# Moving a softmax multiply from VectorE to GpSimd in the neighbourhood attention

**Profile.** The page is one execution under the profiler, slowest core; times in us unless marked ns, Lnnn a source line. Parts: engine busy times, 40 slices in busy tenths (PEclk is TensorE's granted clock), DMA queues, the critical chain, the costliest instruction groups (busy, mean ns, idle before and its releaser), DMA issues.

```text
span 3013.1 us, 45418 instructions
## 1 busy us (share of the span) xinstructions
PE 2833.5 (94%) x18741; PEld 2444.4 (81%) x18741; DVE 1740.7 (58%) x3292; ACT 1272.7 (42%) x2297; POOL 99.9 (3%) x125
## 2 busy tenths in 40 slices
PE   7999988999997969999999998999999999989998
PEld 3578446788876848999989976989999999768998
DVE  1464465545547466677653657676566546476664
ACT  1243444422235454445443433554444434335543
POOL 1000000000003050000000000000000000000000
PEclk9999999999998989999999978999999999699999
DMA  8533333233334224456555421446665544114564
GB/s 275 182 98 99 112 126 109 73 98 98 98 92 100 90 42 142 155 183 170 168 166 169 140 76 37 161 133 175 186 177 167 175 153 146 48 65 154 143 170 122
DMA packets 511517, 397.07 MB, mean 132 GB/s; under 512 B 21848, under 2 KB 487008, under 8 KB 511184
## 3 DMA queue, kind: packets, MB, share of 16 engines
q1 hardware_dynamic: 499808, 385.00, 41.8%
q0 software_dynamic: 2080, 3.53, 1.0%
q10 hardware_dynamic: 9424, 5.64, 0.8%
HBM read 393.08 MB, written 1.05 MB: 131 GB/s over the span
## 4 chain that ended last, share of the span: by engine, by line
PE 84%; DVE 8%; ACT 4%; DMA 1%; issue 1%; ACTq 1%; POOL 1%; SPq 0%; DVEq 0%
PE pv L640 39%; PE pa L640 29%; PE pv L603 9%; PE pa L603 5%; DVE Wl L1583 2%; ACT Wh L1159 2%; PE pa L608 1%; DMA ring<-in_w_mod_dram 1%; ACTq L1336 1%; POOL Pb L2132 0%; ACT Pb L1244 0%; DVE Lb L1720 0%; DVE TMP L1675 0%; DVE HTl L1660 0%; DVE TMP L1653 0%
## 5 line engine op out<-in xcount | busy, mean ns | idle before, releaser
L1583 DVE TENSOR_TENSOR Wl<-ring,Wh 128x1024 fp32r<-128x1024 f32 (+3 forms) x688 | 759.3, 1145 | 376.3 <-ACT Wh L1159 373.8
L1159 ACT ACTIVATE Wh<-ring 128x1024 fp32r<-128x1024 f32 (+3 forms) x688 | 646.9, 990 | 527.1 <-PE pv L640 507.9
L640 PE MATMUL pa<-HTl,Wh 128*128 128x256 f32 (+1 forms) x1648 | 536.4, 326 | 48.7 <-DVE HTl L1660 28.3
L640 PE MATMUL pv<-HTl,Wh 128*128 128x256 f32 (+1 forms) x1872 | 548.1, 293 | 8.5 <-DVE XT L1700 2.2
L640 PE MATMUL pv<-HTh,Wl 128*128 128x256 f32 (+1 forms) x1872 | 538.3, 288 | 0.0
L640 PE MATMUL pv<-HTh,Wh 128*128 128x256 f32 (+1 forms) x1872 | 538.0, 287 | 0.0
L640 PE MATMUL pa<-HTh,Wl 128*128 128x256 f32 (+1 forms) x1648 | 523.9, 318 | 0.0
L640 PE MATMUL pa<-HTh,Wh 128*128 128x256 f32 (+1 forms) x1648 | 523.5, 318 | 0.0
L640 PEld LDWEIGHTS pa<-HTl,Wh 128*128 128x128 f32 x1648 | 323.9, 197 | 78.5 <-issue 46.4
L640 PEld LDWEIGHTS pv<-HTl,Wh 128*128 128x128 f32 x1872 | 360.3, 192 | 24.5 <-issue 9.1
L640 PEld LDWEIGHTS pv<-HTh,Wl 128*128 128x128 f32 x1872 | 360.6, 193 | 3.2 <-issue 0.5
(11 more groups left out here) (223 smaller groups left out, 4214.3 us busy)
## 6 DMA issues: line engine op xcount, KB each, us to landing
ring<-in_ffn_w_gu_dram SPq DMA_DIRECT2D x176, 512.0 KB, 5.1
ring<-in_w_mlp_dram SPq DMA_DIRECT2D x64, 1024.0 KB, 5.3
ring<-in_w_in_dram SPq DMA_DIRECT2D x54, 1024.0 KB, 5.0
ring<-in_w_mod_dram SPq DMA_DIRECT2D x48, 1024.0 KB, 5.3
ring<-in_ffn_w_down_dram SPq DMA_DIRECT2D x64, 704.0 KB, 4.7
ring<-in_a_w_qkv_dram SPq DMA_DIRECT2D x12, 1024.0 KB, 6.0
ring<-in_b_w_qkv_dram SPq DMA_DIRECT2D x12, 1024.0 KB, 5.2
ring<-in_w_out_dram SPq DMA_DIRECT2D x8, 1024.0 KB, 5.1
```

The costliest lines, as they stand in the source:

```text
L640: m = nc.tensor.matmul(o, lhsT=x, rhs=y, start=first and j == 0, stop=last and j == 2)
L1159: ins = nc.scalar.activation(Wh[0:rows, p % SPLIT, a:b], ring[0:rows, i % RING, a:b], ACT.Copy)
L1583: ins = v.tensor_tensor(Wl[0:rows, p % SPLIT, a:b], ring[0:rows, i % RING, a:b], Wh[0:rows, p % SPLIT, a:b].bitcast(F32), ALU.subtract)
```

**Starting point.**

| | before |
|---|---|
| runs, median (lowest to highest) | 3023.68 us (3014.93 to 3024.34) |
| profiled execution, its own time | 3014.93 us |
| its span | 3013.1 us |
| busy over the span: TensorE, VectorE, ScalarE, GpSimd | 94%, 58%, 42%, 3% |
| stretch 1074 to 1102 us: PE, DVE, ACT, POOL busy of 28.00 us | 23.81, 20.11, 20.42, 23.29 |
| stretch 1102 to 1128 us: PE, DVE, ACT, POOL busy of 26.00 us | 24.04, 21.15, 19.97, 16.84 |
| TensorE clock granted in the two stretches | 0.85 and 1.00 |

**Computes.**

```python
s_loc = jnp.where(col_in[None, None, :, None, :], s_loc + bias[None].astype(jnp.float32), -jnp.inf)
s_ctx = jnp.einsum('bqhd,bkhd->bhqk', q_row, k_c).astype(jnp.float32) * ATTN_SCALE
s_all = jnp.concatenate([s_loc.reshape(B, NA_HEADS, GRID_W, n_loc), s_ctx], axis=-1)
prob = jax.nn.softmax(s_all, axis=-1).astype(v_band.dtype)
p_loc = prob[..., :n_loc].reshape(B, NA_HEADS, GRID_W, kr, GRID_W)
o = (jnp.einsum('bhqrk,brkhd->bqhd', p_loc, v_band)
     + jnp.einsum('bhqk,bkhd->bqhd', prob[..., n_loc:], v_c))
```

**Patch.** Head 0's multiply leaves VectorE. GpSimd now multiplies both tiles of a step, head 0 first, and TensorE waits for the same semaphore for both.

```diff
@@ TensorE, near_attention
                         for m in range(2):
-                            ready = pn_ready if m else dv_ready
-                            pe.wait_ge(ready, seen.more(ready))
+                            pe.wait_ge(pn_ready, seen.more(pn_ready))
@@ VectorE, near_attention
                         dve.wait_ge(p_ready, seen.more(p_ready, 2))
-                        u = (s - 1) % 3
-                        v.reciprocal(rr[:, u, :], rs[:, u, :]).then_inc(rr_ready, 1)
-                        dve.wait_ge(rr_ready, seen.more(rr_ready))
-                        v.tensor_scalar(Pb[:, 2 * u, :], Pb[:, 2 * u, :], rr[:, u, 0:1], None, ALU.mult).then_inc(dv_ready, 1)
+                        v.reciprocal(rr[:, (s - 1) % 3, :], rs[:, (s - 1) % 3, :]).then_inc(rr_ready, 1)
@@ GpSimd
                 pool.wait_ge(rr_ready, s + 1)
-                p = Pb[:, s % 3 * 2 + 1, :]
-                nc.gpsimd.tensor_scalar(p, p, rr[:, s % 3, 1:2], None, ALU.mult).then_inc(pn_ready, 1)
+                for m in range(2):
+                    p = Pb[:, s % 3 * 2 + m, :]
+                    nc.gpsimd.tensor_scalar(p, p, rr[:, s % 3, m:m + 1], None, ALU.mult).then_inc(pn_ready, 1)
```

More of the change, by code:

```diff
@@ L407, in program @@
         rr_ready = sem("rr_ready")
-        dv_ready = sem("dv_ready")
         p_ready = sem("p_ready")
```

**Outcome.** Run time went up by 0.67%.

| | before | after |
|---|---|---|
| runs, median (lowest to highest) | 3018.5 us (3008.61 to 3027.4, 14 runs) | 3040.67 us (3025.94 to 3046.18, 14 runs) |
| ratio | 1 | 1.0067, 95% interval 1.0049 to 1.0086 |
| span of the profiled execution | 3013.1 us | 3033.8 us |
| stage: start of the first multiply to end of the last | 50.9 us | 67.0 us |
| multiplies of step 0 to step 8 (starts) | 27.3 us | 37.0 us |

The change made the kernel slower. The ratio is worth 20.2 us (14.8 to 26.0) of 3018.5 us. In the two traces the stage itself grew by 16.0 us: 9.7, 3.75 and 2.6 us in its three parts. The end of the last multiply is the start of the last multiply row plus its length.

The account below looks back on a forecast made before the run. A two-step loop through GpSimd's multiply bounds the stage, and GpSimd's own work the first eight steps. Adding 12.8, 5.3 and 4.2 us gives 22.3 us; 3023.7 + 22.3 = 3046 us, range 3032 to 3064 us.

Parts of the forecast that it names:

- the loop of two steps: Attention stage: multiply, transposes, products, next scores, maxima, reciprocal, multiply two steps later; predicted to bound the stage, 6.79 us a turn before.
- the first eight steps: Steps with masks: GpSimd's two multiplies and two masks become the bound, 5.02 us a step, 12.8 us more.
- the direction: Whole kernel: predicted slower, with a chance of 0.90.
- VectorE's relief: Attention stage: 0.52 us a step taken from VectorE, said to gain little because VectorE mostly waits for TensorE's scores.
- the length of the multiply: GpSimd in the attention stage: each added multiply put at 1.78 us, two back to back at 3.56 us.
- the three later turns: Between the multiplies of steps 8 and 14: each turn grows by 1.78 us, 5.3 us more.
- the way to a time that is not slower: Stage: maxima 0.5 us earlier a step, 8 us over 16, and shorter GpSimd multiplies; chances 0.03 faster, 0.07 same.
- the last two steps' multiplies: End of the stage: a step of 4.23 us and then 3.56 us in place of 3.56 us, 4.2 us more.
- The forecast of a lower clock while TensorE waits: TensorE's part of the loop: more idling could lower its granted clock and lengthen it; no size, only room in the range.

**Why the prediction was right, and where its sum was off.**

**Main cause.** Moving head 0's multiply to GpSimd made the attention stage 16.0 us longer (50.9 to 67.0 us), and the timed kernel 0.67% slower (0.49 to 0.86%, 20.2 us by the ratio, 14.8 to 26.0). VectorE and GpSimd had multiplied the two heads' tiles side by side. Now GpSimd multiplies them one after the other, 3.10 us in place of 1.85 us, and the end of its work releases head 1's transposes, which lie in the loop of two steps that bounds the stage. In the first eight steps, where GpSimd also adds two masks a step, its own queue became the bound (4.46 us a step). Doing it in steps 0 to 7 only lengthened the stage by 9.8 us, in steps 8 to 15 only by 6.4 us; together that is the whole of the stage's growth. The timed differences of those two kernels add up to only 10.5 us (5.4 and 5.1), in part because the granted clock scatters between executions; at equal mean clock they are an estimated 8.3 and 7.2 us, against 14.5 us for the whole change.

**What was right: the direction, and the two bounds.** The prediction said that GpSimd's own queue would bound the first eight steps (two multiplies and two masks), and the loop of two steps the later ones: from a multiply through TensorE's transposes, products and next scores, VectorE's maxima and the reciprocal to the multiply of the next step but one. The chain of waits shows both: 4.46 us of GpSimd a step without a gap, then turns of 7.93 us where they were 6.79. With the masks that GpSimd adds in the first eight steps left out, these steps fell from 37.0 to 32.1 us, and GpSimd again waited 1.66 us a turn for the reciprocal.

**What was right, with too strong a reason: VectorE's relief is worth nothing.** The prediction held that VectorE mostly waits for TensorE's scores. It did not: it was busy for 41.0 of the stage's 50.9 us and waited 5.5 us for scores. But its multiply lay beside the loop, which ran through GpSimd's longer one. With head 0's multiply left out altogether, VectorE worked 7.8 us less, a turn fell by 0.22 us on average, no more than GpSimd's own multiply had become shorter (by up to 0.29 us), and the time did not move (ratio 1.0001, 0.9989 to 1.0013).

**Where it was off: the length of the multiply.** The prediction put 1.78 us for each of GpSimd's multiplies, read from steps in which VectorE multiplied beside it. It measured 1.55 us once VectorE's multiply was gone. So the first eight steps cost 9.7 us more and not 12.8 us (4.46 us a step instead of 5.02, plus 1.3 us in which GpSimd waited for a TensorE still at 1.2 GHz). Each of the three later turns cost 1.25 us more (two multiplies of 1.55 us for one of 1.85 us), 3.75 us and not 5.3. The trace before had it: in the one step in which VectorE's multiply had ended before GpSimd's began, GpSimd's took 1.56 us. The prediction named a shorter multiply, but only as part of the way to a time that is not slower; it belonged in the sum.

**Where it was off: the end.** The prediction let a whole step pass between the last two steps' multiplies, 4.2 us more. But no maxima stand ahead of step 15's reciprocal: it ran at 1135.77 us, only 1.07 us after GpSimd had begun step 14's multiplies. So the four multiplies ran back to back in 6.18 us, and the end cost 2.6 us.

**The sum and the total.** The terms measured 9.7 + 3.75 + 2.6 = 16.0 us, against 22.3 us predicted. That the predicted difference lies so near the timed one (20.2 us) is in part luck: the timed one holds some 4 us that the stage does not show. The totals, 3046 us predicted and 3040.67 us measured, differ mostly because the prediction started from 3023.7 us, the median of three runs, and the median of 14 was 3018.5 us. The forecast of a lower clock while TensorE waits held for the first steps alone: 0.50 for 12.3 us of the stage instead of 5.7 us, which cost the 1.3 us above. In steps 8 to 15 the clock was 1.00, although TensorE was busy for only 24.4 of 31 us in the kernel with the change in those steps alone. At equal mean clock the change costs an estimated 14.5 us, near the stage's 16.0. Whether the rest of the 20.2 us is scatter of the clock or a lower clock on average was not settled.

**What to carry to other kernels.**

Before moving work to an engine with idle time, look at the chain of waits: GpSimd was 3% busy over the span, yet its multiply was 1.86 us of every 6.79 us turn in this stage, and in the first eight steps it was busy for 23.29 of 28.00 us. Count per step what each engine would then hold, and take the larger of that and the loop. Read an instruction's length from the instances that stand as it will stand after the change: alone (1.56 us), and not beside the work that is being removed (1.85 us).

**What the runs showed of the hardware.**

A multiply of a 128x512 float32 tile on GpSimd took 1.56 us alone and 1.85 us when VectorE's multiply on the same kind of tile had just begun; VectorE's own took 0.49 us, and 0.88 us when it came second. VectorE's maxima, which read PSUM, took 422 ns before and after the change, however busy GpSimd was:

```profile
L1759 DVE CUSTOM_DVE_ANT_0 Lb<-pv,con 128x256 f32<-128x256 f32 x28 | 11.8, 422 | 5.9 <-PE pv L603 5.5
L1756 DVE CUSTOM_DVE_ANT_0 Lb<-pv,con 128x256 f32<-128x256 f32 x28 | 11.8, 422 | 10.9 <-PE pv L602 10.9
```

These rows of the kernel before and after, by groups of lines (busy us, mean ns, idle before), also show that VectorE's wait for TensorE's scores doubled, from 5.5 to 10.9 us.

The mean granted clock of one and the same kernel differed between executions, from 0.947 to 0.956 before, and the span with it, from 3027.7 to 3007.1 us: 20.6 us, as much as the timed difference. The spans of two single traces are not enough for a difference of this size; the lengths of the stage in them were, and the kernels with only a half of the change bore them out.
